# Four block-product k pairs per slice of gate and up instead of three, in all eleven slices

### What does this kernel compute?

```python
h = rms_norm(x, norm1_w)
x = x + mixer(h, ...)            # w_in, mLSTM and attention heads, output projection w_out
h = rms_norm(x, norm2_w)
x = x + (jax.nn.silu(h @ w_gate) * (h @ w_up)) @ w_down      # 2048 -> 5632 -> 2048
```

### Which lines change?

Each slice now has four pairs and four plain chunks each of gate and up, slice 0 too, in an order of its own. The sums of x for the pairs are made when the tokens' blocks 1 and 2 have been turned, which is during the output projection, and `third_hi`, `third_lo` grow to hold two pairs. The separate code of the first slice goes away: its gate passes the same evacuation as the others. The weights are laid out in DRAM in the new order.

```diff
-SLICE_ORDER = "ggggPguPuPuuu"
+SLICE_ORDER = "ggPgPgPuPuuu"
 HALF = SLICE_ORDER.count("g")
 N_PAIRS = SLICE_ORDER.count("P")
-PAIR_K = [12, 14, 10][:N_PAIRS]
+PAIR_K = (8, 10, 4, 6)
+PLAIN_K = [k for k in range(0, KT, 2) if k not in PAIR_K]
+FIRST_ORDER = "gguuPPgPgPuu"
...
-    for i in range(1, FF_SLICES):
+    for i in range(FF_SLICES):
...
-EVAC_AT = 20
+EVAC_AT = 22
...
-        third_hi = sb("third_hi", [NG], F32R, ff)
-        third_lo = sb("third_lo", [NG], F32R, ff)
+        third_hi = sb("third_hi", [CH], F32R, ff)
+        third_lo = sb("third_lo", [CH], F32R, ff)
...
@@ tensor
-            first_slice()
...
-            for i in range(1, FF_SLICES):
+            for i in range(FF_SLICES):
                 ff_slice(i)
...
@@ scalar
+                if n == OUT0 + 2 * GC + 2 * LAG + 1:
+                    act.wait_ge(third_ready, 1)
+                    act.activation(third_hi[:], stage[:].rearrange("p a n -> p (a n)"), ACT.Copy).then_inc(third_hi_done, 1)
+                if n == OUT0 + 3 * GC + 2 * LAG + 1:
+                    act.wait_ge(e_summed, 1)
+                    act.activation(sum_hi, stage[:].rearrange("p a n -> p (a n)"), ACT.Copy).then_inc(e_hi_done, 1)
...
@@ vector
+            def x1_sums(g):
+                turned_x = scaled[:].rearrange("p t (j h s) -> p t j h s", j=2, h=2)
+                e = stage[:].rearrange("p a (e j s) -> p (a e) j s", e=2, j=2)
+                if g == 1:
+                    block_sums([[turned_x[:, t, :, h, :] for t in range(TT)] for h in range(2)],
+                               [e[:, m] for m in range(4)], third_step, 0).then_inc(third_ready, 1)
+                if g == 2:
+                    dve.wait_ge(third_lo_done, 1)
+                    block_sums([[turned_x[:, t, :, h, :] for t in range(TT)] for h in range(2)],
+                               [e[:, m] for m in range(4)], e_step, 0).then_inc(e_summed, 1)
...
+                    x1_sums((n - OUT0) // GC - 1)
+                if n == OUT0 + 3 * GC - 1:
+                    dve.wait_ge(third_hi_done, 1)
+                    dve.tensor_tensor(third_lo[:], stage[:].rearrange("p a n -> p (a n)"), third_hi[:].bitcast(F32),
+                                      ALU.subtract).then_inc(third_lo_done, 1)
...
+                    if c == 1 and not i:
+                        dve.wait_ge(e_hi_done, 1)
+                        dve.tensor_tensor(sum_lo, stage[:].rearrange("p a n -> p (a n)"),
+                                          sum_hi.bitcast(F32), ALU.subtract).then_inc(e_lo_done, 1)
```

More of the change, by code:

```diff
@@ L95, in plan @@
 def plan():
-    steps = [Step("one", n, n, 0, 0) for n in range(FF0 + FF_CHUNKS)]
-    load, pair, starts = FF0 + FF_CHUNKS, 0, []
+    steps = [Step("one", n, n, 0, 0) for n in range(FF0)]
+    load, pair, starts = FF0, 0, []
     def add_pair(index):
@@ L103, in add_pair @@
         load, pair = load + 2, pair + 1
-    for i in range(1, FF_SLICES):
+    for i in range(FF_SLICES):
         starts.append(len(steps))
         count = {"g": 0, "u": 0, "P": 0}
-        for kind in SLICE_ORDER:
+        for kind in SLICE_ORDER if i else FIRST_ORDER:
             if kind == "P":
@@ L128 @@
 PLAN, STARTS = plan()
-SLICE_START = [FF0] + STARTS[:FF_SLICES - 1]
-DOWN_START = STARTS[FF_SLICES - 1:]
+SLICE_START, DOWN_START = STARTS[:FF_SLICES], STARTS[FF_SLICES:]
 STEPS = SLICE_START[2] - SLICE_START[1]
 LAST_USE = {st.load + (st.part == 3): n for n, st in enumerate(PLAN) if st.kind != "pair" or st.part >= 2}
-PAIR_END = max(c for c in range(STEPS) if PLAN[SLICE_START[1] + c].kind == "pair")
-EVAC_AT = 20
+PAIR_END = [max(c for c in range(STEPS) if PLAN[n + c].kind in ("pair", "g")) for n in SLICE_START]
+EVAC_AT = 22
 DOWN_PAIR_END = [max([n for n in range(DOWN_START[p], len(PLAN)) if PLAN[n].kind == "pair"
@@ L289, in hybrid_block_kernel @@
         evac_step = sem("evac_step")
-        third_full = sem("third_full")
+        third_ready = sem("third_ready")
         third_step = sem("third_step")
@@ L687, in _ @@
                     turn(res[:, :, NG * (g - 1):NG * g], aux[0:2], turned)
[L690 to L705, removed]
             def three(bank, hi, lo, slot, half, start, stop):
@@ L717, in summed @@
             def summed(e, j):
-                if j == 2:
-                    return third_hi[:, P * e:P * (e + 1)], third_lo[:, P * e:P * (e + 1)]
-                cols = slice(2 * P * e + P * j, 2 * P * e + P * (j + 1))
+                cols = slice(2 * P * e + P * (j % 2), 2 * P * e + P * (j % 2 + 1))
+                if j >= 2:
+                    return third_hi[:, cols], third_lo[:, cols]
                 return sum_hi[:, cols], sum_lo[:, cols]
@@ L729, in ff_pair @@
                 three(acc[0], *tile(k + 1, 0), (n + 1) % SPLIT, 0, False, end)
-                three(acc[2], *summed(E3, j), (n + 1) % SPLIT, 1, begin, False).then_inc(chunk_used, 1)
+                three(acc[2], *summed(E3, j), (n + 1) % SPLIT, 1, begin and i > 0, False).then_inc(chunk_used, 1)
                 pe.wait_ge(lo_done, n + 3)
-                if begin:
+                if begin and i:
                     pe.wait_ge(hid_lo_done, 2 * i)
+                if begin and not i:
+                    pe.wait_ge(turn_lo, 12)
                 three(q5, *summed(E5, j), (n + 2) % SPLIT, 0, begin, end)
@@ L742, in ff_slice @@
                     st = PLAN[n]
[L743 to L746, removed]
+                    c = n - SLICE_START[i]
+                    if c == 0:
+                        pe.wait_ge(*((pre_ready, 2 * i) if i else (x1_ready, 6)))
+                    if i == 0 and c == 2:
+                        pe.wait_ge(x1_ready, 8)
+                    if i == 0 and c == 3:
+                        pe.wait_ge(turn_lo, 10)
+                        turn(res[:, :, NG * 3:NG * 4], aux[0:2], turned)
+                    if i == 0 and c == FIRST_ORDER.index("P"):
+                        pe.wait_ge(e_lo_done, 1)
+                        pe.wait_ge(third_lo_done, 1)
+                    if i == 0 and st.kind in ("g", "u"):
+                        pe.wait_ge(turn_lo, 6 + 2 * (PLAIN_K[st.index] // 4))
                     if st.kind == "pair" and st.part == 0:
@@ L753, in ff_slice @@
                             for t in range(TT):
-                                begin = st.index == 0 and kk == 0 and (st.kind == "g" or t == 1)
+                                begin = st.index == 0 and kk == 0 and (i == 0 or st.kind == "g" or t == 1)
                                 end = st.index == HALF - 1 and kk == 1 and st.kind == "u"
-                                mm = three(banks[t], *tile(2 * st.index + kk, t), n % SPLIT, kk, begin, end)
+                                mm = three(banks[t], *tile(PLAIN_K[st.index] + kk, t), n % SPLIT, kk, begin, end)
                         mm.then_inc(chunk_used, 1)
-                    if n == SLICE_START[i] + 1:
+                    if i and c == 1:
                         turn_hidden(i)
@@ L812, in _ @@
                     if p == 0 and k == 0:
-                        pe.wait_ge(pre_ready, 2 * FF_SLICES - 2)
-                        pe.wait_ge(evac_step, 6 * FF_SLICES - 4)
+                        pe.wait_ge(pre_ready, 2 * FF_SLICES)
+                        pe.wait_ge(evac_step, 6 * FF_SLICES - 2)
                     if p == 1 and k == 0 and DOWN_PAIRS[0]:
@@ L1039, in hidden_hi, with gate @@
                                    aux[t][:].rearrange("p (k s) -> p k s", k=4), ACT.Copy).then_inc(hid_hi_done, 1)
[L1041 to L1045, removed]
-                for t in range(TT):
[L1047 to L1053, removed]
+            def gate(i):
+                if i:
+                    act.wait_ge(hid_ready, 2 * i)
+                else:
+                    act.wait_ge(r2_ready, 1)
+                for t in range(TT):
+                    act.wait_ge(pre_ready, 2 * i + t + 1)
                     act.activation(gated[:, t, :], scaled[:, t, :], ACT.Silu,
@@ L1077, in _, with ff_slice @@
                     x1_hi((n - OUT0) // GC - 1)
[L1079 to L1085, removed]
+                if n == OUT0 + 2 * GC + 2 * LAG + 1:
[4 more added lines that the diff above has]
+                    act.activation(sum_hi, stage[:].rearrange("p a n -> p (a n)"), ACT.Copy).then_inc(e_hi_done, 1)
+            def ff_slice(i):
+                for c in range(STEPS):
+                    split_hi(SLICE_START[i] + c)
+                    if c == 4 and i:
+                        hidden_hi(i)
+                    if c == LAG - 1 and not i:
                         x1_squares(3)
-                    if c == 2 * LAG:
+                    if c == 2 * LAG and not i:
                         x1_hi(3)
@@ L1090, in first_slice @@
                         act.activation(root, tot, ACT.Sqrt, bias=eps, scale=1.0 / D).then_inc(x1_root, 1)
[L1091 to L1103, removed]
                     if c == EVAC_AT:
-                        act.wait_ge(chunk_used, SLICE_START[i] + PAIR_END + 1)
```

(95 more changed lines are left out.)

### Where does the old version spend its time?

How to read it: one execution, slowest core, us unless ns; L and a number is a source line. 1 busy time by engine, 2 the same in 40 slices (tenths; PEclk the granted TensorE clock), 3 DMA queues, 4 the chain that set the end, 5 groups by cost and what they waited for, 6 DMA issues and landing times.

```text
span 1100.3 us, 12977 instructions
## 1 busy us (share of the span) xinstructions
PE 1093.0 (99%) x4943; PEld 906.0 (82%) x4943; DVE 854.7 (78%) x1037; ACT 616.5 (56%) x771; POOL 2.2 (0%) x16
## 2 busy tenths in 40 slices
PE   9999999999999999999999999999999999999998
PEld 7888887888888888888888888888888888888886
DVE  5676546765565566898998998999999889878885
ACT  8566476754545455556555565555555555635552
POOL 0000000000000000000000000000000000000000
PEclk9999999999999999999999999999999999999999
DMA  9755544564565656456565564664665765675662
GB/s 355 280 179 183 189 138 135 181 210 165 159 190 171 203 174 209 154 193 209 188 215 188 194 227 164 214 216 159 212 216 181 229 194 170 210 228 174 197 204 97
DMA packets 60062, 213.31 MB, mean 194 GB/s; under 512 B 6748, under 2 KB 6880, under 8 KB 60000
## 3 DMA queue, kind: packets, MB, share of 16 engines
q1 hardware_dynamic: 59704, 212.37, 58.8%
q10 hardware_dynamic: 296, 0.11, 0.0%
HBM read 210.35 MB, written 2.10 MB: 193 GB/s over the span
## 4 chain that ended last, share of the span: by engine, by line
PE 98%; DMA 1%; DVE 0%; ACT 0%; SPq 0%; issue 0%; ACTq 0%
PE acc L488 14%; PE acc L491 14%; PE acc L490 14%; PE acc L711 11%; PE acc L709 11%; PE acc L710 11%; PE aux L710 3%; PE aux L709 3%; PE aux L711 3%; PE aux L491 3%; PE aux L490 3%; PE aux L488 3%; PE aux L502 2%; DMA w_raw<-in_weights 1%; PE aux L552 0%; DVE w_lo L1150 0%
## 5 line engine op out<-in xcount | busy, mean ns | idle before, releaser
L1150 DVE TENSOR_TENSOR w_lo<-w_raw,w_hi 128x1024 fp32r<-128x1024 f32 (+1 forms) x477 | 545.9, 1173 | 175.5 <-ACT w_hi L852 173.4
L852 ACT ACTIVATE w_hi<-w_raw 128x1024 fp32r<-128x1024 f32 (+1 forms) x477 | 476.5, 1018 | 312.9 <-PE acc L711 90.4
L709 PE MATMUL acc<-w_lo,act_hi 128*128 128x512 f32 x473 | 185.0, 391 | 0.0
L711 PE MATMUL acc<-w_hi,act_hi 128*128 128x512 f32 x473 | 184.2, 389 | 0.0
L710 PE MATMUL acc<-w_hi,act_lo 128*128 128x512 f32 x473 | 184.0, 389 | 0.0
L488 PE MATMUL acc<-w_lo,act_hi 128*128 128x512 f32 x448 | 178.0, 397 | 1.2 <-DVE w_lo L1150 1.2
L491 PE MATMUL acc<-w_hi,act_hi 128*128 128x512 f32 x448 | 174.8, 390 | 0.0
L490 PE MATMUL acc<-w_hi,act_lo 128*128 128x512 f32 x448 | 174.5, 389 | 0.0
L711 PEld LDWEIGHTS acc<-w_hi,act_hi 128*128 128x128 f32 x473 | 88.8, 188 | 18.5
L710 PEld LDWEIGHTS acc<-w_hi,act_lo 128*128 128x128 f32 x473 | 88.8, 188 | 18.1
L709 PEld LDWEIGHTS acc<-w_lo,act_hi 128*128 128x128 f32 x473 | 88.8, 188 | 18.1
(11 more groups left out here) (271 smaller groups left out, 1270.0 us busy)
## 6 DMA issues: line engine op xcount, KB each, us to landing
w_raw<-in_weights SPq DMA_DIRECT2D x391, 512.0 KB, 4.1
res<-in_x SPq DMA_DIRECT2D x4, 512.0 KB, 9.0
out<-res SPq DMA_DIRECT2D x8, 256.0 KB, 3.7
xt<-in_x_turned SPq DMA_DIRECT2D x3, 512.0 KB, 8.1
xt<-in_x_turned SPq DMA_DIRECT2D x2, 256.0 KB, 3.8
w_raw<-in_weights SPq DMA_DIRECT2D x2, 256.0 KB, 3.6
run_all<-neg_rows SPq DMA_DIRECT2D x1, 512.0 KB, 4.4
w_if<-in_gate_w ACTq DMA_DIRECT2D x1, 64.0 KB, 5.7
```

What stands on the lines that cost most here:

```text
L709: pe.matmul(bank[:], hi, w_lo[:, slot, cols], start=start, stop=False)
L711: return pe.matmul(bank[:], hi, w_hi[:, slot, cols], start=False, stop=stop)
L852: act.activation(w_hi[:, n % SPLIT, cols], w_raw[:, src % RAW, cols], ACT.Copy).then_inc(hi_done, 1)
L1150: dve.tensor_tensor(w_lo[:, n % SPLIT, cols], w_raw[:, src % RAW, cols], w_hi[:, n % SPLIT, cols].bitcast(F32), ALU.subtract).then_inc(lo_ ...
```

### How long did it take before?

| | before |
|---|---|
| median time of 3 runs | 1102.52 us (1102.43 to 1102.55) |
| time of the profiled execution | 1102.09 us |
| its span | 1100.3 us |
| TensorE (PE) busy | 1093.0 us, 99% |
| VectorE (DVE) busy | 854.7 us, 78% |
| ScalarE (ACT) busy | 616.5 us, 56% |
| granted TensorE clock | 0.999 |
| HBM traffic | 193 GB/s |
| chain that ended last | PE 98%, DMA 1% |

### What was predicted before the run?

The prediction took the slices' bound to pass from TensorE to VectorE, 44.3 us per slice against 42.43 before. Ten slices at 19 us and the first at 1 gave 1102.5 + 20 = 1122.5 us; it predicted 1122, range 1112 to 1131 us.

### Did it help?

Change in run time: +2.1%.

The changed kernel takes 1125.83 us (median of 4 runs, 1125.11 to 1127.51) against 1102.47 us: a ratio of 1.021, 95% interval 1.0198 to 1.0222. It is slower by 23.4 us.

A forecast was written before the change was run, and what follows sets the result against it.

The forecast's parts named there:

- VectorE had 3 us per slice to spare and needed over 4: In the slices: about 3.1 us of VectorE idle per 42.43 us slice, against an estimated 4.4 us added by a pair.
- TensorE saves 42 matmuls, 9.3 us, and would need 41.8 us per slice: In the slices: 21 instead of 24 matmuls per added pair, 0.221 us each; 9.3 us saved, TensorE's slice about 41.8 us.
- VectorE needs 43.7 us per slice: In the slices: VectorE's 39.3 us plus an estimated 4.4 us for the added pair gives 43.7 us.
- about 0.6 us of handoffs between engines: In each slice: handoffs that stay, about 0.6 us, bringing VectorE's 43.7 us to 44.3 us.
- Ten slices cost 19 us: Ten slices gaining one pair each: 10 x 1.9 = 19 us added, as the bound passes to VectorE.
- The first slice costs 1 us: First slice: four pairs, some 18 us of VectorE, where it had none; only 1 us added to the time.
- splits made ahead: Entering the first slice: splits already made, given as the reason for adding only 1 us there.
- Moving the sums of x into the output projection is free: Output projection: the moved sums of x cost nothing, as VectorE is half idle there.
- the output matmuls give nothing back: After the slices: output matmuls are bounded by TensorE and give nothing back.
- the other way that the forecast allowed for: In the slices: splits made ahead and instruction overlap cover VectorE's excess, TensorE stays the bound, 1093 us; chance of faster 0.07.

### Why was the prediction right?

The forecast was 1122 us, slower, and 1125.8 was measured. The main cause is as it said: the fourth pair gives VectorE more work than it takes off TensorE, and VectorE had 3 us per slice to spare and needed over 4: its busy time per slice rose from 39.3 to 43.4 us, and the slice from 42.42 to 44.31. The forecast's steps, one by one:

- TensorE saves 42 matmuls, 9.3 us, and would need 41.8 us per slice. Right: with two pairs' sums of weights left out and the first pair one chunk later, so that nothing held TensorE, ten slices took 41.81 us each.
- VectorE needs 43.7 us per slice and about 0.6 us of handoffs between engines, 44.3. Right in the sum: the slice took 44.31 us, with VectorE busy 98% of the time (313.68 of 320 us), which is 43.4 us of a slice and 0.9 us idle; two small misses cancel, and the 0.6 us had no working of its own. That this total is the limit shows in the run that only moved the first pair one chunk later: it took away TensorE's wait for the hidden tile, 11.5 us in the trace, and the time stayed, 1126.9 us.
- Ten slices cost 19 us. Measured 18.9.
- The first slice costs 1 us. This term was mis-sized: it cost about 4.7, and these 3.7 us make up the 3.3 us by which the forecast's sum (1122.5 us) fell short. The trace of the changed kernel shows six waits of TensorE there, 5.2 us in all, four of them long: three at the first two pairs (1.22, 0.66, 0.94), where VectorE had first to finish the last block of x and its norm, and 2.04 at the last plain chunk, whose split comes behind the start of the slice's evacuation. Before, TensorE waited for nothing in that stretch. The same four (1.21, 0.66, 0.94, 2.04) stay when the sums of weights of each slice's third and fourth pair are left out and the order of the later slices is changed, so they don't hang on those two pairs' sums; that the block of x and the evacuation cause them is read from the trace, and no run moved these. The forecast counted on splits made ahead, but the ring holds only four.
- Moving the sums of x into the output projection is free, and the output matmuls give nothing back. Right: the first slice began 0.1 us later, and the output matmuls lasted 229.4 us in both.

What the prediction did not see is a second limit just under the first. From the end of a slice's last pair, VectorE goes through the evacuation, the gate product, several splits and the first pair's sums in program order before it makes the low part of the hidden tile. This frees the PSUM banks that TensorE needs at the first pair, which now comes after two plain chunks instead of four. With VectorE relieved of two pairs' sums the slice still took 43.42 us on account of this chain, and the time only fell to 1116.7 us. It adds nothing to the measured outcome, because VectorE's total is the longer of the two. With two pairs' sums left out and the first pair one chunk later, the time fell by 26 us to 1099.6 us; whoever eased VectorE alone would have found 9 of them. Even then the kernel was only 2.9 us faster than before, not 9.3, because the first slice's loss stayed: the other way that the forecast allowed for, TensorE staying the bound and the whole saving showing at 1093 us, was not reached even so. One thing was not tried: by the code, TensorE stops for the banks one product (three matmuls) before the first that writes them.

That VectorE's work is cause enough by itself was shown in the kernel before: with four low parts more made in each of ten slices and nothing else changed, it took 1130.6 us or 1140.5 us, by the place of the work, against 1102.5 us.

On prices, the Trainium skill ("VectorE: DVE Perf Modes", section on the TRN2 errata) gives (N + 151) / 0.96 ns for a float32 addition of two tensors; an estimate by it is 691 ns at 512 columns and 1224 at 1024. The traces agree: 692 and 1225 ns for the sums of weights.

### What carries over to other kernels?

When a saving on the busiest engine is paid for with work on the next one, put that added work against the next engine's idle time in the same stage, per period, before counting the saving: here about 4.2 us were added where 3.1 us were idle, and the 0.6 us that TensorE saved per slice could not show. When relief of the suspected engine gives back only a part, look for a second limit nearly as long, and take both away in one run: here single steps brought -1 and 9 us, and the two together 26. Idle time is not all of use to added work: with 4.8 us more of VectorE's work per slice in the kernel before, totals alone would make the slice some 1.7 us longer, and it became 3.2 us longer with the work at the slice's start and 3.9 us with it in the middle. In the second case VectorE still stood idle for 1.2 us per slice just ahead of the added work, because the four split buffers were full.

### What did the runs show of the hardware?

A busy share of TensorE hid the loss. In the slices it fell from 320.00 to 309.77 of 320 us, by 3.2%, while the number of matmuls and transposes run in that time fell by 6.0% (1,445 to 1,359) and the busy time of the weight loads by 6.6% (265.35 to 247.82). Back to back, matmuls start 0.227 us apart while each is drawn 0.39 us long, so a wait is partly covered by the drawn end of the matmul ahead of it. TensorE at the wait for the hidden tile in the changed kernel (start us, us, idle in brackets; the `hid_hi` and `hid_lo` that these matmuls read are the sums of x, which are kept in the last part of the same tiles):

```profile
586.05 0.39 PE L694 MATMUL acc<-w_hi,hid_lo 128*128 128x512 f32 x1
586.28 0.39 PE L695 MATMUL acc<-w_hi,hid_hi 128*128 128x512 f32 x1
587.79 0.47 PE L693 MATMUL aux<-w_lo,hid_hi 128*128 128x512 f32 x1 [1.12 <-DVE hid_lo L1415]
```

The next matmul starts 1.51 us after the last one, 1.28 us later than without a wait, where the profile shows 1.12 us idle. The Trainium skill ("Perfetto Trace Analysis", "Identifying the Most-Contended Engine") says that matmul busy time is no good measure of how near TensorE is to its roofline (the most that it could do), and that the busy time of weight loads, beside the share of peak arithmetic, should be used instead. These rows agree: the weight loads' 6.6% is near the 6.0% of the work, and the matmuls' 3.2% is not.
